# Delta rule of prompt tiles 1 to 3 in stages of their own among the expert units

**Profile.** One profiled execution on the slowest core, in us unless ns is written; L12 is line 12 of the kernel. 1 busy time (PEld: TensorE's weight loads), 2 busy tenths in 40 slices (PEclk: granted clock), 3 DMA queues, 4 the chain that ended last, 5 costly groups with the idle time before them and its releaser, 6 DMA issues. The chain is left out here.

```text
span 2181.2 us, 19317 instructions
## 1 busy us (share of the span) xinstructions
PE 1607.1 (74%) x5420; PEld 845.1 (39%) x5420; DVE 1465.2 (67%) x3504; ACT 497.7 (23%) x1355; POOL 830.1 (38%) x733
## 2 busy tenths in 40 slices
PE   5999669777866777776767786667667565777767
PEld 3548559765423332333333343323333232332321
DVE  3224454333388779979789888799577776784854
ACT  1213232112114321243112342212111111111211
POOL 0001034310043443344434444333766556562442
PEclk9999879766989798888888899899778787789989
DMA  4201030015479999989999899999899999999997
GB/s 188 80 4 39 29 122 1 1 42 211 137 320 375 381 416 419 393 326 413 418 419 419 325 419 412 418 420 420 299 399 417 417 417 383 418 394 410 389 420 317
DMA packets 111218, 667.67 MB, mean 306 GB/s; under 512 B 13132, under 2 KB 18540, under 8 KB 41288
## 3 DMA queue, kind: packets, MB, share of 16 engines
q0 software_dynamic: 83456, 587.24, 66.4%
q1 hardware_dynamic: 27656, 79.19, 9.7%
HBM read 657.59 MB, written 12.29 MB: 307 GB/s over the span
## 5 line engine op out<-in xcount | busy, mean ns | idle before, releaser
L1717 POOL DMA_INDIRECT ex_uv<-in_peer_uv_dram,ex_pick x544 | 669.3, 1230 | 879.9 <-PE ex_out L1810 353.9
L1810 PE MATMUL ex_out<-ex_uv,ex_diag 128*128 128x512 f32 (+1 forms) x1404 | 763.3, 688 | 289.8 <-ACT ex_diag L1789 260.1
L1732 DVE CUSTOM_DVE_ANT_0 ex_uv<-ex_uv,ex_xn 128x1024 f32<-128x1024 f32 x544 | 656.4, 1220 | 170.6 <-DMA ex_uv<-in_peer_uv_dram,ex_pick 163.4
L1810 PEld LDWEIGHTS ex_out<-ex_uv,ex_diag 128*128 128x128 f32 (+1 forms) x1404 | 272.9, 207 | 712.3 <-ACT ex_diag L1789 423.3
L1751 DVE SCALAR_TENSOR_TENSOR ex_hres<-ex_uv,ex_w,ex_hres 128x1024 f32<-128x1024 f32 x193 | 246.3, 1276 | 0.0
L1777 ACT ACTIVATE ex_ge<-ex_dots 128x2 f32<-128x2 f32 x272 | 55.3, 203 | 806.1 <-DVE ex_dots L1732 805.9
L1789 ACT ACTIVATE ex_diag<-sc_ident,ex_w 128x128 f32<-128x128 f32 x319 | 124.5, 391 | 200.0 <-DVE ex_w L1742 199.8
L1995 PE MATMUL r_pq<-ex_ring,r_xnT 128*128 128x512 f32 (+1 forms) x160 | 83.8, 665 | 26.3 <-DMA ex_ring<-in_peer_wq_dram 18.2
L1152 POOL DMA_INDIRECT sa_region<-in_cache_rows_dram,sa_page_row x64 | 72.0, 1126 | 21.4 <-issue 19.2
L398 PE MATMUL pj_acc<-sw_w_rest,sh_mixX 128*128 128x512 f32 (+3 forms) x160 | 64.5, 546 | 0.0
L333 DVE COPY sh_h_tok<-pj_acc 128x512 f32<-128x512 f32 (+3 forms) x10 | 5.7, 572 | 79.1 <-PE pj_acc L398 79.1
(11 more groups left out here) (463 smaller groups left out, 2153.1 us busy)
## 6 DMA issues: line engine op xcount, KB each, us to landing
ex_ring<-in_peer_wq_dram SPq DMA_DIRECT2D x40, 512.0 KB, 10.6
ex_ring<-in_w_o_dram SPq DMA_DIRECT2D x24, 512.0 KB, 10.7
ex_uv<-in_peer_uv_dram,ex_pick POOLq DMA_INDIRECT x544, 13.5
pj_w_conv<-in_w_in_dram SPq DMA_DIRECT2D x3, 2048.0 KB, 8.0
sw_w_rest<-in_w_in_dram SPq DMA_DIRECT2D x5, 912.0 KB, 16.2
as_win<-in_win_rows_dram SPq DMA_DIRECT2D x8, 512.0 KB, 7.9
out_dram<-in_state_win_kv_dram SPq DMA_DIRECT2D x1, 4064.0 KB
sg_cs<-in_w_in_dram SPq DMA_DIRECT2D x3, 912.0 KB, 10.1
```

Source lines behind the costliest of these rows:

```text
L1717: pool.indirect_dma_start(self.uv[:, j % SLOTS, :], None, self.I["peer_uv"], bass.IndirectOffsetOnAxis(self.pick[:, m % 2, k:k + 1], 0))\
L1732: dve.tensor_tensor_reduce(u, u, self.xn[:, m % 2, :], 1.0, 0.0, ALU.mult, ALU.add, self.dots[:, n // BATCH % 2, at:at + 1])\
L1810: mm = pe.matmul(self.out[0:r, half, :], self.diag[:, i % D_SLOTS, 0:r], self.uv[:, s, c:c + 512], start=(j == ours[0]), stop=(j == ours[-1]))
```

**Timings so far.**

- median of 3 runs: 2179.23 us (2176.66 to 2185.63)
- span of the profiled execution: 2181.2 us
- busy in the span: TensorE, VectorE, ScalarE, GpSimd: 1607.1, 1465.2, 497.7, 830.1 us
- delta stage: about 269 to 498 us
- first expert gather issued: 612.38 us
- moved by DMA: 667.67 MB, mean 306 GB/s

**Reference program.**

```python
h = rmsnorm(x, norm1) @ w_in                       # 544 x 1024 @ 1024 x 3360
conv_out = silu(causal_conv(h[:, :1536]))          # q, k, v of 4 heads x 128
o_g, s = gated_delta_chunked(q, k, v, g, beta, s0) # state 128 x 128 a head, carried over the prompt
o_g = rmsnorm(o_g) * silu(z)
o_n = sparse_attention(...)                        # three branches
hres = x + concat([o_g, o_n]) @ w_o                # 1024 x 1024
q = rmsnorm(hres) @ w_q                            # 1024 x 1024, then top 16 of 128 x 128 keys, 8 heads
y = hres + sum_k gate_k * gelu(xn . u[eid_k]) * v[eid_k]   # 128 experts a token, rows of 2 x 1024
```

**Modification.** The front delta stage now handles tile 0 and the sample tile alone. It writes the convolved rows (`cs`) and the output gates (`zs`) of tiles 1 to 3 and the triangular masks to DRAM. Tiles 1 to 3 get a new stage each, `delta_tile_stage`, ahead of their attention: it reads those rows back, takes its working buffers from the ring of weight slots and carries the state in SBUF. Before, the product of the delta half of the mixed rows with `w_o` was made for tiles 1 to 4 in the routing of tile 0 (`add_halves`) and kept in DRAM; now each routing multiplies all eight chunks of `w_o`. The number of ring chunks goes from 64 to 80, and the plan gets new unit numbers. The diff, cut to its core:

```diff
 def delta_stage(nc, I, O, S):
...
     NP = TILES - 1
     SM = TILES - 1
+    NOW = [0, SM]
+    at = {m: i for i, m in enumerate(NOW)}
...
-            sp.wait_ge(st_ok, NP * GH)
-            sp.dma_start(O["gdn_prompt"][0, 0].rearrange("h k v -> k h v"), st[:, :, :]).then_inc(stored, 16)
+            for m in range(1, NP):
+                sp.dma_start(S.cs_dram[m - 1], S.cs[:, :, m * P:(m + 1) * P]).then_inc(spilled, 16)
+            sp.dma_start(S.masks_dram, S.masks[:, :, :]).then_inc(spilled, 16)
+            sp.wait_ge(zg_ok, TILES)
+            for m in range(1, NP):
+                sp.dma_start(S.zs_dram[m - 1], S.zs[:, m, :]).then_inc(spilled, 16)
...
-            for m in range(TILES):
-                r = ROWS[m]
-                dve.wait_ge(kT_mm, m + 1)
-                dve.tensor_tensor(kn[0:r, m, :, :], pb[0][0:r, :, :], bc(rinv[0:r, m, 4:8], r, P), ALU.mult)\
+            for i, m in enumerate(NOW):
+                r = ROWS[m]
...
-            for n, m in enumerate(scan):
+            for n, m in enumerate(NOW):
...
-                act.activation(S.mixG[:, :, m * P:m * P + r], pb[m % 2][:, :, 0:r], ACT.Copy).then_inc(og_out, 1)
+                act.activation({0: S.mixG, SM: S.mixS}[m][:, :, 0:r], pb[i % 2][:, :, 0:r], ACT.Copy).then_inc(og_out, 1)
...
             y_product(0)
             for q, (lv, m) in enumerate(items):
                 r = ROWS[m]
-                if q + 1 < len(items):
+                if q >= 1 and not early[q]:
+                    y_product(q)
...
 def attend_prompt_stage / attend_sample_stage, block.sync
...
+            if m >= 1:
+                ex.weights(sp, ex.chunk(m, 0) + W_SLOTS)
...
-                ex.load_halves(sp)
...
 class Experts:
...
-            if j == SLOTS - 4:
-                pool.wait_ge(self.half_out, 16 * (TILES - 1))
...
-        return k if m == 0 else CHUNKS + (CHUNKS - GH) * (m - 1) + k - GH
+        return CHUNKS * m + k
...
-    def add_halves(self, pe):
-
-        pe.wait_ge(self.wh_in, 16 * GH)
-        pe.wait_ge(self.xh_in, 16 * (TILES - 1))
-        for m in range(1, TILES):
-            r = ROWS[m]
-            if m >= 2:
-                pe.wait_ge(self.half_ok, m - 1)
-            for part in range(2):
-                c = slice(part * 512, part * 512 + 512)
-                pe.matmul(self.out[0:r, part, :], self.S.ident[0:r, 0:r], self.x_half[0:r, m - 1, c],
-                          start=True, stop=False)
-                for k in range(GH):
-                    mm = pe.matmul(self.out[0:r, part, :], self.S.mixG[:, k, m * P:m * P + r], self.w_half[:, k, c],
-                                   start=False, stop=(k == GH - 1))
-            mm.then_inc(self.half_mm, 1)
...
-PLAN = [("attend", 0, 0), ("route", 0, 20), ("attend", 1, 46), ("route", 1, 104), ("attend", 2, 146), ("route", 2, 208),
-        ("attend", 3, 258), ("route", 3, 322), ("sample", 4, 466), ("route", 4, 502)]
+PLAN = [("attend", 0, 0), ("route", 0, 20), ("delta", 1, 46), ("attend", 1, 68), ("route", 1, 122), ("delta", 2, 152),
+        ("attend", 2, 184), ("route", 2, 240), ("delta", 3, 270), ("attend", 3, 310), ("route", 3, 364),
+        ("sample", 4, 470), ("route", 4, 502)]
...
 def shares():
...
-            takes, of = {"attend": (1, 2), "sample": (1, 2), "end": (1, 3)}.get(
+            takes, of = {"attend": (1, 2), "sample": (1, 2), "delta": (1, 2), "end": (1, 3)}.get(
...
 def route_stage(nc, I, O, S, ex, m, n0, n1):
...
-            ex.weights(sp, ex.chunk(m + 1, GH) + W_SLOTS)
-            if m == 0:
-                ex.store_halves(sp)
-                sp.wait_ge(ex.half_out, 16 * (TILES - 1))
...
-                ks = range(GH if first == 0 else 0, KD)
+                ks = range(GH if first == 0 and m == 0 else 0, KD)
...
-            project(mixed, lambda k: S.mixA[:, k - GH, 0:r], 0, 0, 0.15)
+            delta = S.mixS if sample else S.mixG
+            project(mixed, lambda k: S.mixA[:, k - GH, 0:r] if k >= GH else delta[:, k, 0:r], 0, 0, 0.15)
...
-            if m == 0:
-                ex.add_halves(pe)
...
+def delta_tile_stage(nc, I, O, S, ex, m, n0, n1):
+    STEPS = 7 + 2 * (LEVELS - 1) + 6
+    at = lambda i: n0 + int((n1 - n0) * i / STEPS)
+    level = lambda lv, part: at(7 + 2 * (lv - 1) + part)
+    tail = lambda i: at(7 + 2 * (LEVELS - 1) + i)
+    last_tile = m == TILES - 2
+    with ExitStack() as ctx:
+        a = scope(nc, ctx, f"d{m}", light=True)
+        ring = ex.ring[:, :, :].rearrange("p s (two h n) -> p (s two) h n", two=2, h=GH)
+        kn, knT, vb, aT, L, Y = (ring[:, i, :, :] for i in range(6))
+        LM = [ring[:, 6 + i, :, :] for i in range(2)]
+        dm, dt_ = Y, LM[1]
+        cs = a.sb("cs", [P, CT, P])
+        U, T = cs[:, GH:2 * GH, :], cs[:, 2 * GH:3 * GH, :]
+        zs, masks = a.sb("zs", [P, GH, P]), a.sb("masks", [P, MASKS, P])
+        upper, neg_strict, neg_upper, join = split_masks(masks)
+        ss, rst = a.sb("ss", [P, GH]), a.sb("rst", [P, GH])
+        junk = a.sb("junk", [P, P], BF16)
+        pb = [a.ps(f"pb{i}", [P, GH, P]) for i in range(6)]
+        f = {n: x[:, m, :] for n, x in S.factors.items()}
+        rinv, gl, st = S.rinv[:, m, :], S.gl[:, m, :], S.st
+        bc = lambda x: x.unsqueeze(2).to_broadcast([P, GH, P])
+        hb = lambda x: x.unsqueeze(1).to_broadcast([P, GH, P])
...
+        @block.sync
+        def _(sp):
+            sp.dma_start(cs[:, :, :], S.cs_dram[m - 1]).then_inc(cs_in, 16)
+            sp.dma_start(masks[:, :, :], S.masks_dram).then_inc(masks_in, 16)
+            sp.dma_start(zs[:, :, :].rearrange("p h n -> p (h n)"), S.zs_dram[m - 1]).then_inc(zs_in, 16)
+            sp.wait_ge(zs_in, 16)
+            sp.wait_ge(masks_in, 16)
+            sp.wait_ge(cs_in, 16)
...
+        @block.tensor
+        def _(pe):
...
+            ex.pe(pe, at(7))
+            for lv in range(1, LEVELS):
+                pe.wait_ge(lm_ok, lv + 1)
+                pe.wait_ge(ut_ok, 2 * lv - 1)
+                for h in range(GH):
+                    mm = pe.matmul(pb[1][:, h, :], LM[lv % 2][:, h, :], U[:, h, :], start=True, stop=True)
+                mm.then_inc(y_mm, 1)
+                ex.pe(pe, level(lv, 1))
+                pe.wait_ge(y_sb, lv)
+                pe.wait_ge(ut_ok, 2 * lv)
+                for h in range(GH):
+                    mm = pe.matmul(pb[2][:, h, :], T[:, h, :], Y[:, h, :], start=True, stop=True)
+                mm.then_inc(u_mm, 1)
+                if lv < LEVELS - 1:
+                    for h in range(GH):
+                        mm = pe.matmul(pb[3][:, h, :], Y[:, h, :], T[:, h, :], start=True, stop=True)
+                    mm.then_inc(t_mm, 1)
+                ex.pe(pe, level(lv, 2))
+            for h in range(GH):
+                mm = pe.matmul(pb[0][:, h, :], knT[:, h, :], st[:, h, :], start=True, stop=True)
...
+        @block.vector
+        def _(dve):
...
+            ex.dve(dve, at(7))
+            for lv in range(1, LEVELS):
+                ex.dve(dve, level(lv, 1))
+                dve.wait_ge(u_mm, lv)
+                dve.tensor_tensor(U[:, :, :], U[:, :, :], pb[2][:, :, :], ALU.subtract).then_inc(ut_ok, 1)
+                if lv < LEVELS - 1:
+                    dve.wait_ge(t_mm, lv)
+                    dve.tensor_tensor(T[:, :, :], T[:, :, :], pb[3][:, :, :], ALU.subtract).then_inc(ut_ok, 1)
+                ex.dve(dve, level(lv, 2))
...
+        @block.scalar
+        def _(act):
...
+            ex.act(act, at(7))
+            for lv in range(1, LEVELS):
+                act.wait_ge(y_mm, lv)
+                act.wait_ge(l_ok, 1)
+                if lv >= 2:
+                    act.wait_ge(u_mm, lv - 1)
+                    act.wait_ge(t_mm, lv - 1)
+                act.activation(Y[:, :, :], pb[1][:, :, :], ACT.Copy).then_inc(y_sb, 1)
+                ex.act(act, level(lv, 1))
+                ex.act(act, level(lv, 2))
...
+        @block.gpsimd
+        def _(pool):
...
+            for lv in range(2, LEVELS):
+                if lv == 2:
+                    pool.wait_ge(lt_mm, 1)
+                    pool.wait_ge(ut_ok, 2)
+                else:
+                    pool.wait_ge(y_mm, lv - 2)
+                pool.tensor_tensor(LM[lv % 2][:, :, :], L[:, :, :], hb(join[:, lv, :]), ALU.mult).then_inc(lm_ok, 1)
+                ex.pool(pool, level(lv - 1, 2))
...
 def decoder_step(...):
...
+            elif stage == "delta":
+                delta_tile_stage(nc, I, O, S, ex, m, n0, n1)
```

More of the change, by code:

```diff
@@ L589, in delta_stage @@
             "x_ok", "kdx_ok", "sds_mm", "sst_ok", "rst_ok", "zg_ok", "og_ok", "ogT_mm", "og_out"))
-        items = [(lv, m) for lv in range(1, LEVELS) for m in (range(TILES) if lv < SAMPLE_LEVELS else range(NP))]
+        items = [(lv, m) for lv in range(1, LEVELS) for m in (NOW if lv < SAMPLE_LEVELS else NOW[:1])]
         before = [max([i for i in range(q) if items[i][1] == items[q][1]], default=None) if q else None
                   for q in range(len(items))]
-        scan = list(range(NP)) + [SM]
```

(133 more changed lines are left out.)

307 lines of the change are left out of this document (217 added, 90 removed).

**After the run.** New time over old: 1.0377, so slower.

The kernel after takes 2265.51 us (median of 4 runs, 2261.78 to 2266.08), the kernel before 2178.91 us: a ratio of 1.0377, with an interval of 1.0349 to 1.0404. It is slower by 87 us.

What follows compares the result with a forecast made beforehand. The prediction took dependent chains to bound the front and DMA the rest after the first gather. It summed 2179 - 91 (shorter front) + 34 (added bytes) + 20 (uneven delta stages) = 2142 us, range 2105 to 2195.

Steps and rivals of the forecast that it cites:

- The limits: Before the first gather at 612 us, dependent chains bound the work; after it DMA, share 0.98 at 396 GB/s over 1541 us.
- The gathers start about 91 us earlier: Front before the first gather: work for three tiles leaves it, so the gathers start about 91 us earlier.
- preparation and first inversion step: Front: preparing three fewer tiles at about 6.2 us each saves 19 us, the first inversion step about 5 us more.
- the levels: Front inversion: 72 us with four prompt tiles becomes six levels of 8 us, 50 us for one tile; 22 us saved.
- the scan: Front: the scan of four prompt tiles took 53 us, 13 each; three fewer save about 37 us.
- everything behind it: Front after the scan: norm and output save some 6 us, the dropped half products 2 us.
- The added bytes cost 34 us: Expert phase: 8.4 MB of ring chunks and 5.1 MB of rows, masks and gates, 13.5 MB at 396 GB/s, cost 34 us.
- A delta stage is one dependent chain, near 90 us: New delta stages: levels, preparation and tail sum to near 90 us, beside 26 to 30 units taking 68 to 78 us.
- The slots ahead absorb most of that; I allow 20 us: Delta stages: slots ahead absorb most of the unevenness of added TensorE and VectorE work; 20 us allowed for the rest.
- The strongest way to the other side: Delta stages: hand-overs queue behind expert work, 50 us longer each, DMA idle 110 us, about 2230 us; slower by over 0.5%: 0.13.

**Why the prediction was wrong.**

The main cause, measured: the delta rule of tiles 1 to 3, moved from a stretch where it cost 95 us together with the rest of what left it, costs 104 us among the expert units. With the three new stages emptied but everything else kept, the kernel took 2161.5 us and not 2265.5. Two more parts come on top. The whole output projection in each routing costs 35 to 41 us (2224.9 us with the delta half left out), and the new plan, by which the older stages have fewer units beside them, 33 us (the kernel before with that plan alone took 2214.5 us). With the 95 us by which the front got shorter, the parts add up: 2179 - 95 + 104 + 41 + 33 = 2262 us, against 2265.5 measured.

**The limits (front bound by chains, expert phase by DMA at a share of 0.98) were read rightly.** The first gather moved and the end did not follow it.

**The gathers start about 91 us earlier: right.** They start 95 us earlier, 517.0 us and not 612.4, and the terms held as well: preparation and first inversion step saved 22 us (forecast 24), the levels 27 (22), the scan 40 (37) and everything behind it 6 (8). A level of a tile alone took 6.9 us in the front, forecast 8.

**The added bytes cost 34 us: right as bytes, not as the price of what moved them.** The whole kernel moved 11.8 MB more; the expert phase alone moved 15.3 MB more (635.9 and 620.6, summed over the transfers of the traces), 39 us at the 396 GB/s of before; the forecast had 13.5 MB.

**"A delta stage is one dependent chain, near 90 us": the size was wrong, and in the unexpected direction.** Run without units a stage takes 64 us, with levels of 3.85 us.

**"The slots ahead absorb most of that; I allow 20 us": this is the step that failed.** Beside the 13 us for the reloaded bytes this was all that the sum held for the delta stages, 33 us against the 104 measured. The idle share on average was taken as room. Bare, with nothing woven in, the 26, 30 and 30 units take 65, 73 and 76 us and the chain 64 us; had they overlapped, the stage would have stayed near 76. They took 98, 110 and 115.

Where the 104 us went can be read from the transfers of the two traces, with the stages filled and emptied. Some 13 us are the 5.1 MB of reloads. DMA was idle for some 60 us more. The other 30 or so are gathers that took longer for the same bytes, 332 ns and not 325 for a packet of 8 KB on average over the expert phase, and 343 and not 319 in the three stages; no run shows why. Four things in the trace go with the idle time, and no run separated them:

- Each engine works through its instructions in the order of the program. TensorE goes from a product of the chain to expert sums, which wait for ScalarE and VectorE. Levels that took 3.85 us alone took 5 to 13 us. The Trainium skill, "PSUM — Partial Sum Buffer", section "Engine vs sequencer instructions", says that the queues of ScalarE, VectorE and GpSimd are strictly first in, first out and that matmuls start and complete in program order. The trace agrees: in the level of 13 us the copy that the chain's next product needs was done at 949.3 us, but the product ran at 956.67, behind expert sums. The first of these waited 5.9 us for VectorE to take the last tile's sum out, a wait that each change of tile has without the chain, too. In the timeline of the kernel after:

```profile
946.14 1.05 PE L2227 MATMUL d_pb<-d_cs,ex_ring 128*128 128x128 f32 x8
948.72 0.57 ACT L2341 ACTIVATE ex_ring<-d_pb 128x512 f32<-128x512 f32 x1
953.12 3.75 PE L1812 MATMUL ex_out<-ex_uv,ex_diag 128*128 128x512 f32 x4 [5.92 <-DVE ex_hres L1771]
956.67 1.74 PE L2233 MATMUL d_pb<-ex_ring,d_cs 128*128 128x128 f32 x8
959.28 1.13 PE L2227 MATMUL d_pb<-d_cs,ex_ring 128*128 128x128 f32 x8
```

- VectorE is nearly full by itself: 59.4 of 73 us with bare units, and the delta rule adds 17 us of its own (16.7 us busy in a stage without units). The 76 us would fill the 73.
- VectorE's instructions got longer where GpSimd multiplied masks: the dot product took 1396 ns on average in the second stage and 1220 in the emptied one, some 8 us a stage with the other lines. In a window of 100 us of the woven stage VectorE was busy for 80.8.
- The stage opens with a load that was not asked for earlier. TensorE waited for the reloaded rows for 27.1 us over the three stages (waits of TensorE in the kernel after):

```profile
PE d_pb L2195 <- DMA d_cs<-scratch_cs: 27.1, 3, 10.4
```

It came to its next expert sums only after that, so GpSimd issued no gather for 14.2, 10.7 and 14.0 us. In the 24 us around the end of each pause DMA was busy for 0.53, 0.58 and 0.51 of the time: 33 us idle of the 46 in the three stages. This is the largest single gap in each of them. No run asked for the rows earlier, so what that would give back is not known.

**Nothing in the sum stood for the routing's longer projection beyond its bytes.** With four ring slots and eight chunks the second half of `w_o` cannot lie ready: TensorE waited 34.0 us for it and VectorE 58.7 us for the finished product, against 7.0 us with four chunks. **Nor was there a term for the plan's borders.** 144 units beside the sample stage became 106, and the work beside them stayed.

**The strongest way to the other side** (hand-overs queue behind expert work, each stage 50 us longer than its units, DMA idle for 110 us, about 2230 us) named the kind of thing that happened. Its sizes were off: with the delta rule in it a stage took 33 to 39 us longer than without, 46 us of DMA's idle time lay in the three stages, and its time was low, for it left out the projection and the plan.

The measured lines behind the second and third points, the second delta stage of the kernel after, by group (count, busy us, mean ns, idle before):

```profile
L1737 DVE CUSTOM_DVE_ANT_0 ex_uv<-ex_uv,ex_xn 128x1024 f32<-128x1024 f32 x30 | 41.3, 1396 | 2.9 <-PEq L95 2.8
L1756 DVE SCALAR_TENSOR_TENSOR ex_hres<-ex_uv,ex_w,ex_hres 128x1024 f32<-128x1024 f32 x15 | 20.2, 1349 | 0.0
L1747 DVE TENSOR_TENSOR ex_w<-ex_ge,ex_gate 128x2 f32<-128x2 f32 x15 | 4.4, 295 | 2.8 <-ACT ex_ge L1782 2.8
```

and of the kernel with the stages emptied:

```profile
L1737 DVE CUSTOM_DVE_ANT_0 ex_uv<-ex_uv,ex_xn 128x1024 f32<-128x1024 f32 x30 | 36.2, 1220 | 10.3 <-DMA ex_uv<-in_peer_uv_dram,ex_pick 7.6 <-PEq L95 2.5
L1756 DVE SCALAR_TENSOR_TENSOR ex_hres<-ex_uv,ex_w,ex_hres 128x1024 f32<-128x1024 f32 x15 | 19.1, 1275 | 0.0
...
L1747 DVE TENSOR_TENSOR ex_w<-ex_ge,ex_gate 128x2 f32<-128x2 f32 x15 | 2.3, 153 | 0.0
```

The idle column tells the stages apart. Bare, VectorE waits for gathers, so DMA sets the pace; with the delta rule woven in, no wait for a gather is left on that line, and the pace is set inside the core.

**What to carry to other kernels.**

Before work is moved beside a DMA-bound phase, look for room in the stretch where it goes, not in the average over the span: VectorE was busy for 78% of the expert phase, but for 59 of the 73 us of that stretch, with 17 us to be added. That sum is a floor and no forecast, for the stretch took 110 us. A dependent chain woven by a fixed order into other work can cost more than the longer of the two, here 110 us from 73 and 64 (one after the other they would be 137), and this can be priced by three runs: bare, alone and woven. Look at the opening of a moved stage first: a load that is asked for only there holds up every engine's other work behind it. Count also what the move takes from its neighbours: units that hid other stages, and ring slots that had held all of a routing's weights.

**What the runs showed of the hardware.**

A VectorE instruction on 128x2 numbers can take 1.22 us instead of 0.15 when GpSimd multiplies two tensors at the same time. In the three delta stages of the kernel after, 11 of these small instructions overlapped such a multiplication of GpSimd and took 1189 ns on average; the 32 others took 154. The dot product is hit as well: 23 that overlapped took 1802 ns on average, 64 that did not took 1220. With the weighted sum (13 at 1526 ns, 30 at 1277) VectorE was busy for 28 us longer by this over the three stages. GpSimd's gather instructions do not do it: in the emptied stages, where GpSimd issued nothing else, none of the 84 dot products took more than 1227 ns. In the timeline of the kernel after:

```profile
975.06 1.44 POOL L2378 TENSOR_TENSOR ex_ring<-ex_ring,d_masks 128x512 f32<-128x512 f32 x1
...
975.30 1.22 DVE L1747 TENSOR_TENSOR ex_w<-ex_ge,ex_gate 128x2 f32<-128x2 f32 x1
```

It ends at 976.52, just after GpSimd's multiplication ends at 976.50. The Trainium skill, "SBUF — State Buffer", section "Who interferes with whom", says that a `tensor_tensor` of VectorE with both inputs in SBUF contends with GpSimd's reads, and that the port pair which the two share is an exclusive lock; the trace agrees. No run here took the GpSimd work away alone, so how much of the 28 us reached the 104 is not known.
